# Products of zeros on TensorE in five waits of a fused two-block kernel: first attention, scan, norm of the mixer's output

## The chip, the cores and the metric

The kernel runs on one core of one Trainium2 chip. The metric is device time in microseconds (us) from launch to end, as the median of several executions. Five engines work side by side, each with its own instruction stream, and they hand work to each other through semaphores: TensorE (PE; its weight loads are shown as PEld), VectorE (DVE), ScalarE (ACT), GpSimd (POOL) and SyncE (SP), which issues the weight transfers.

## The reference, cut to what matters

Batch 1, 512 tokens of width 1024, all in float32. A first block of two layers (a gated mixer with a Fourier transform, then window attention over 512 tokens with 256 context keys) is followed by a second block (a state-space scan beside stick-breaking attention, an output product, a norm, and a feed-forward layer).

```python
# first block, second layer: window attention, 16 heads of 64, 4 query blocks of 128
s_win = einsum(qb, kb) * scale ; s_ctx = einsum(qb, k_ctx) * scale
p = sink_softmax(concatenate([s_ctx, s_win]), sink_b)
o = einsum(p, vals)
...
# second block: chunked scan, chunks of 128 over 16 meta tokens and 512 tokens
Acs = cumsum(Adt)                                # per head, within a chunk
seg = Acs[..., :, None] - Acs[..., None, :]
...
# output of the mixer, its norm, and the feed-forward layer
mix = concatenate([y_ssd, y_sb]) @ w_out
h = h + rms_norm_2(mix, mix_post_g)
xn = rms_norm_2(h, ffn_pre_g)
gu = xn @ w_up
```

## The kernel before, in words

Everything lies transposed: 128 features on the partitions, tokens along the free axis. Every weight matrix comes in slabs of 128 output features by 1024 input features. SyncE fetches a slab into a ring of two (`raw`), GpSimd splits it into a high and a low part (`w_hi`, `w_lo`, lines 754 and 756), and TensorE multiplies with three products for each 128 input features (`products`, lines 2293, 2294 and 2296: high by high, high by low, low by high). These products are most of TensorE's time. The order of the work on each engine is written out by hand; an engine waits only where a semaphore is awaited (`wait_ge`).

PSUM has eight banks, 512 float32 columns each: `gemm_ps` are banks 0, 1 and banks 2, 3; `pair_ps` are banks 4, 5 and banks 6, 7. `zeros` is a 128 by 128 tile that is filled at the start. A product of float32 operands (not of the split halves) stands in the trace as two matmul records, a transpose as one.

The three places that the change touches:

- **First attention** (lines 2578 to 2655). After the `gc` slabs, TensorE turns the values (line 2567), sums the modulation (line 2572), and then runs a software pipeline of `NS` = 32 steps plus 3 over `st`. `score(u)` makes the scores of one head and one query block (lines 2592 to 2601; it waits for the exponentials of unit u-2, line 2588, because two score buffers alternate). VectorE takes the maximum (lines 1783, 1785), ScalarE the exponential (line 1115), `turn_probs(u)` transposes the probabilities (line 2614), ScalarE copies them out (line 1128), and `values` multiplies them with the values (line 2638). In step 0 only the scores of units 0 and 1 are made. In step 1 comes `score(2)`, then `turn_probs(0)`, `score(3)`, `turn_probs(1)`.
- **Scan** (lines 2723 to 2797). `chunk_turn(0, 0)` transposes the first chunk (lines 2727 to 2730). VectorE scales it (lines 1996 to 2004) and raises `chunk_scaled`. Then `chunk` makes the cumulative sums (lines 2737, 2738), turns them into rows (line 2743), and does slab products of the `z` weights between the steps of the scan (`beside`, `z_chunks`).
- **Norm of the mixer's output** (lines 2967 to 3006). After the last product of the output matrix, VectorE adds the last part (line 2187), ScalarE squares it (line 1390) and VectorE adds the squares (line 1467). `sums_end` then clears five columns with a small product of zeros (line 2266), awaits the squares and sums them over the partitions by products with ones (line 2269). VectorE, ScalarE and VectorE make the reciprocal root (lines 2191, 1392, 1485), and `sums_rows` spreads it over the partitions (line 2277). VectorE then normalises, adds and prepares the operand of the feed-forward layer chunk by chunk (lines 2168, 2172, 2180, with ScalarE's line 1403), and the first `up` slab starts, with four transposes (line 2982) and two sums of squares (line 2992) behind each of its eight chunks; ScalarE squares (line 1413) and copies the transposes out (line 1399) between them.

Of the kernel before, what the change touches and what calls it, by code (L numbers as in the profile page):

```python
# [13 lines left out]
P = 128  # L14
# [139 lines left out]
def two_blocks(nc, x, c, ctx, c_ctx, norm_g, ada_w, ada_b, w_in_ab, v_norm_g, spatial_w, spatial_b,  # L154
# [5 lines left out]
    with stack:  # L160
# [6 lines left out]
        def size(shape):  # L167
            return (int(np.prod(shape[1:])) * 4 + 31) // 32 * 32

        def sb(name, shape, dt=F32):  # L170
            t = at(name, shape, cursor[0], dt)
            cursor[0] += size(shape)
            return t
# [15 lines left out]
        zeros = sb("zeros", [P, P])  # L189
# [15 lines left out]
        def plan(*items, start=None):  # L205
            at_ = stage0 if start is None else start
            made = []
            for name, shape, *dt in items:
# [20 lines left out]
                                     start=layer0)  # L229
# [3 lines left out]
                            start=layer0 + size([P, UV_EARLY, SX]))  # L233
# [7 lines left out]
            start=ring0 + size([P, ADA_RING, KH, ADA_W]) + size([P, 4 * ADA_B0 - 1]))  # L241
# [14 lines left out]
                                  start=layer0 + sum(size(item[1]) for item in att_plan[:8]))  # L256

        ada_ring1, = plan(("ada_ring1", [P, ADA_RING, KH, ADA_W]),
                          start=layer0 + sum(size(item[1]) for item in att_plan[:5]))
# [4 lines left out]
                                    start=layer0 + sum(size(item[1]) for item in att_plan[:5]))  # L264
        sq1, hp1 = plan(("sq1", [P, 3, SX]), ("hp1", [P, 3, SX]),
                        start=layer0 + 2 * size([P, KC, S]) + size([P, 4, SX]))
# [3 lines left out]
                            start=layer0 + size([P, Q_EARLY, S]))  # L270
# [7 lines left out]
                      start=layer0 + sum(size(item[1]) for item in att_plan[:5]) + size([P, KC, T2]))  # L278
# [3 lines left out]
                            start=stage0 + 2 * size([P, KC, T2]) + size([P, KC, TP]))  # L282
# [40 lines left out]
        def bank(b, n=1):  # L323
            return ps[:, 512 * b:512 * (b + n)]
# [37 lines left out]
        def all_evacuated(eng, name):  # L362

            last = BLOCK0[name] + SLABS[name] // PER[name]
            eng.wait_ge(s_evac[0], 1 + (last + 1) // 2)
            eng.wait_ge(s_evac[1], 1 + last // 2)
# [56 lines left out]
        def rstd_rows(name, c0, n):  # L423
            base = NORMS[name][2]
            return pair_ps[0][:, base + c0:base + c0 + n]
# [1833 lines left out]
        def _(pe):  # L2259
            mm = nc.tensor.matmul  # L2260

            def sums_end(name):

                k0, tiles, _, sq, _ = NORMS[name]
                o = pair_ps[1]
                mm(o[:, 0:len(tiles)], zeros[:, :], zeros[:, 0:len(tiles)], start=True, stop=True)
                pe.wait_ge(s["sq_used"], 8 * k0 + 8)
                for t, (c0, n) in enumerate(tiles):
                    ins = mm(o[0:n, t:t + 1], sq[:, 2, c0:c0 + n], ones[:, 0:1], start=False, stop=True,
                             skip_group_check=True)  # L2270
                ins.then_inc(s["ssq"], 1)

            def sums_rows(name):
                k0, tiles, _, _, _ = NORMS[name]
                pe.wait_ge(s["rstd"], k0 + 1)
                for t, (c0, n) in enumerate(tiles):
                    ins = mm(rstd_rows(name, c0, n), rstd[0:n, t:t + 1].to_broadcast([n, P]), ident[0:n, 0:n],
                             start=True, stop=True)
                ins.then_inc(s["rstd_rows"], 1)
# [25 lines left out]
            def gemm(name, hi, lo, segs, ready=None, cuts=((0, KC),), beside=None, odd_segs=None, each=None, between=None):  # L2305
# [6 lines left out]
                def body(i, ready=None):  # L2312
                    for jb in range(u):
                        b = b0 + jb

                        pe.wait_ge(s_evac[b % 2], 1 + b // 2 + (i if u == 2 else 0))
                        for h, (k0, kn) in enumerate(cuts):
                            j = jb * per + h
                            slot = (g0 + j) % 2

                            pe.wait_ge(s["split_half"], g0 + j + 1 + u * per * i)
                            products(gemm_ps[b % 2], hi, lo, w_hi[:, slot, :, :], w_lo[:, slot, :, :], kn, k0,
                                     odd_segs if odd_segs and jb else segs,
                                     h == 0, h == per - 1, ready=ready if jb == 0 else None,
                                     rest=g0 + j + 1 + u * per * i,
                                     each=each if ready and jb == 0 else None)
                            if between and h == 0:
                                between(i, jb)
# [4 lines left out]
                if n > u:  # L2333
                    with pe.Fori(1, n // u) as i:
                        body(i)

            def turn_cols(v, o):
                r = VEC_ROWS[v]
                nc.tensor.transpose(o[:, 0:r], vec_in[0:r, v, :], ident[0:r, 0:r]).then_inc(s["vec_turned"], 1)
# [180 lines left out]
            for h in range(4):  # L2520
                if h >= 2:
                    pe.wait_ge(s["ya_ready"], h - 1)
                for t in range(SX // P):
                    ins = mm(pair_ps[h % 2][:, t * P:(t + 1) * P], vt[:, t, h * P:(h + 1) * P], swT[:, h, :],
                             start=True, stop=True)
# [8 lines left out]
            def q_slab(n):  # L2534
                b, g = BLOCK0["q"] + n, SLAB0["q"] + n
                pe.wait_ge(s_evac[b % 2], 1 + b // 2)
                pe.wait_ge(s["split_half"], g + 1)
                return gemm_ps[b % 2], w_hi[:, g % 2, :, :], w_lo[:, g % 2, :, :], g + 1
# [15 lines left out]
            for n in range(Q_EARLY, KC):  # L2554
                o, w_h, w_l, split = q_slab(n)
# [14 lines left out]
            for a in range(ADA_L1):  # L2570
                for c_ in range(2):
                    ins = mm(bank(7)[:, 2 * a + c_:2 * a + c_ + 1], ada_acc1[:, 0, c_, a * P:(a + 1) * P], ones[:, 0:1],
                             start=True, stop=True)
# [44 lines left out]
            def sum_rows(st):  # L2618

                pe.wait_ge(s["recips"], st + 1)  # L2620
                if st >= 2:

                    pe.wait_ge(s["att_gate"], st - 1)
                nc.tensor.transpose(att_rows(st), recip[:, st % 4, :], ident[:, :]).then_inc(s["att_rows"], 1)

            def values(st):

                g, c2, n = STEPS[st]
                lo, nb = att_lat(n)
                tiles = [S // P, S // P + 1] + list(range(lo, lo + nb))  # L2630
                last = len(tiles) - 1
                pe.wait_ge(s["att_in"], 3 * g + 2)
                pe.wait_ge(s["p_copied"], 2 * st + 2)
                if att_lasts(2 * st + 2):
                    pe.wait_ge(s["p_last"], att_lasts(2 * st + 2))
                for b in range(last + 1):
                    for par in range(2):
                        ins = mm(att_out(st)[HEAD * par:HEAD * par + HEAD, :], v_st[:, g % 2, tiles[b], :],  # L2638
                                 pT[:, (2 * st + par) % PT_BUFS, b * P:(b + 1) * P], start=(b == 0), stop=(b == last))
                        if b == last:  # L2640
                            ins.then_inc(s["att_out"], 1)

            for st in range(NS + 3):
                if st < NS:
                    score(2 * st)
                if st >= 3:
                    values(st - 3)
                if 1 <= st <= NS:
                    turn_probs(2 * st - 2)
                if st < NS:  # L2650
                    score(2 * st + 1)
                if 2 <= st < NS + 2:
                    sum_rows(st - 2)
                if 1 <= st <= NS:
                    turn_probs(2 * st - 1)
# [12 lines left out]
            o = pair_ps[1]  # L2668
# [9 lines left out]
            for t, (c0, n) in enumerate(TILES_2):  # L2678
                ins = mm(PRE_ROWS[:, c0:c0 + n], pre_r[0:n, 4 + t:5 + t].to_broadcast([n, P]), ident[0:n, 0:n],
                         start=True, stop=True)  # L2680
            ins.then_inc(s["pre_rows"], 1)
            for t, (c0, n) in enumerate(TILES_X):
                ins = mm(FINAL_ROWS[:, c0:c0 + n], pre_r[:, t:t + 1].to_broadcast([P, P]), ident[:, :],
                         start=True, stop=True)
# [38 lines left out]
            def chunk_turn(i, j):  # L2723

                pe.wait_ge(s["chunk_in"], 2 * j + 2 + 4 * i)
                for k in range(KC):
                    nc.tensor.transpose(bank(2, 2)[:, k * P:(k + 1) * P], xst[j % 2][:, k, :], ident[:, :])
                for g in range(2):
                    nc.tensor.transpose(pair_ps[1][:, g * P:(g + 1) * P], xst[j % 2][:, KC + g, :], ident[:, :])
                nc.tensor.transpose(pair_ps[1][:, 2 * P:3 * P], dt_t[:, :], ident[:, :])\  # L2730
                    .then_inc(s["chunk_turned"], 1)
# [59 lines left out]
                ins.then_inc(s["ssd_state"], 1)  # L2791

            chunk_turn(0, 0)
            with pe.Fori(0, NT // 2) as i:
                for j in range(2):
                    chunk(i, j, True)
# [163 lines left out]
            for t, (c0, n) in enumerate(TILES_3):  # L2960
                ins = mm(rstd_rows("sbn", c0, n), mix_n[0:n, 25 + t:26 + t].to_broadcast([n, P]), ident[0:n, 0:n],
                         start=True, stop=True)
# [4 lines left out]
            for n, k in enumerate(MIX_ORDER):  # L2967
# [4 lines left out]
                        pe.wait_ge(s["mix_b"], k - 1)  # L2972
                mix_products(KC + n, 0, KC)
            pe.wait_ge(s["mix_a"], KC)
            sums_end("post")
            sums_rows("post")
            def turn_x_tok(k):

                if k:
                    pe.wait_ge(s["x_tok_taken"], k)  # L2980
                for t in range(S // P):
                    ins = nc.tensor.transpose(X_TOK_PS[:, t * P:(t + 1) * P],
                                              xT[:, k, META + t * P:META + (t + 1) * P], ident[:, :])
                ins.then_inc(s["x_tok_turned"], 1)
# [80 lines left out]
```

## Time and profile before

| what | value |
|---|---|
| median of 3 runs | 1650.12 us |
| lowest, highest run | 1646.32 us, 1650.59 us |
| profiled execution, its own time | 1649.12 us |
| its span, first to last instruction | 1647.3 us |
| PE busy | 1557.9 us (95%) |
| POOL busy | 898.8 us (55%) |
| DVE busy | 1038.3 us (63%) |
| mean granted clock of TensorE | 0.979 |

### The profile page before, as it was taken

How to read it: one execution, taken by the hardware profiler on the slowest of the kernel's cores; microseconds unless marked ns; L12 is line 12 of the kernel's file. 1: busy time of each engine (PE TensorE's matmuls, PEld its weight loads, DVE VectorE, ACT ScalarE, POOL GpSimd, SP SyncE). 2: the span in 40 equal slices, each digit the busy share in tenths (PEclk: the TensorE clock that was granted, in tenths of full speed). 3: DMA queues.
4: the chain of work that ended last, by engine and by line, in shares of the span. 5: the costliest groups of instructions: out<-in, count | busy, mean ns of one | idle time of the engine just before them, and what ended most of it. 6: DMA issues, size and time to landing. Idle time of an engine off the chain costs nothing.

```text
span 1647.3 us, 28932 instructions
## 1 busy us (share of the span) xinstructions
PE 1557.9 (95%) x10628; PEld 1355.0 (82%) x10628; DVE 1038.3 (63%) x1591; ACT 514.1 (31%) x1099; POOL 898.8 (55%) x838
## 2 busy tenths in 40 slices
PE   5999999999999999999988999999997999999997
PEld 3888877898878888998987878888996899898885
DVE  4599846479748867786767887774335656654001
ACT  4311012131146663333335555554114111111101
POOL 1454531566673408664427743444572777777774
PEclk9999999999999999999999999999998999999999
DMA  9337421222210003222111111111230333333332
GB/s 318 116 118 214 143 71 55 87 77 90 83 33 2 27 1 89 78 77 62 41 39 51 40 52 51 38 52 52 65 94 22 99 92 89 89 94 106 93 88 90
DMA packets 208567, 131.06 MB, mean 80 GB/s; under 512 B 5294, under 2 KB 194254, under 8 KB 208350
## 3 DMA queue, kind: packets, MB, share of 16 engines
q1 hardware_dynamic: 208478, 129.82, 26.5%
q8 instruction: 62, 1.02, 0.3%
q14 instruction: 27, 0.22, 0.0%
HBM read 127.71 MB, written 2.10 MB: 79 GB/s over the span
## 4 chain that ended last, share of the span: by engine, by line
PE 82%; DVE 10%; ACT 4%; issue 2%; DMA 1%; SPq 0%; DVEq 0%; ACTq 0%
PE ps L2293 21%; PE ps L2294 21%; PE ps L2296 21%; PE ps L2614 2%; PE ps L2638 2%; DVE sb_sum L2119 2%; PE ps L2931 1%; DVE op_lo L1510 1%; DMA ada_first<-in_ada_w 1%; PE ps L2907 1%; PE ps L2839 1%; PE ps L2601 1%; PE ps L2592 1%; PE ps L2499 1%; DVE hp L1499 1%
## 5 line engine op out<-in xcount | busy, mean ns | idle before, releaser
L754 POOL TENSOR_SCALAR w_hi<-raw 128x512 fp32r<-128x512 f32 x370 | 277.8, 751 | 644.9 <-PE ps L2296 247.6
L756 POOL TENSOR_TENSOR w_lo<-raw,w_hi 128x512 fp32r<-128x512 f32 x370 | 528.0, 1427 | 30.9
L2293 PE MATMUL ps<-xn_hi,w_hi 128*128 128x264 f32 (+1 forms) x800 | 236.5, 315 | 13.1 <-ACT xbc L1205 4.7
L2293 PE MATMUL ps<-op_hi,w_hi 128*128 128x512 f32 x608 | 215.5, 354 | 1.9 <-DVE op_lo L1510 1.7
L2294 PE MATMUL ps<-xn_lo,w_hi 128*128 128x264 f32 (+1 forms) x800 | 214.5, 288 | 0.0
L2294 PE MATMUL ps<-op_lo,w_hi 128*128 128x512 f32 x608 | 204.9, 354 | 0.0
L2296 PE MATMUL ps<-op_hi,w_lo 128*128 128x512 f32 x608 | 177.9, 352 | 0.0
L2293 PEld LDWEIGHTS ps<-xn_hi,w_hi 128*128 128x128 f32 x800 | 153.9, 192 | 26.9 <-issue 13.6
L2293 PE MATMUL ps<-u_hi,w_hi 128*128 128x258 f32 (+1 forms) x528 | 163.2, 323 | 5.7 <-DVE u_lo L2180 5.4
L2296 PE MATMUL ps<-xn_hi,w_lo 128*128 128x264 f32 (+1 forms) x800 | 164.1, 287 | 0.0
L2294 PE MATMUL ps<-u_lo,w_hi 128*128 128x258 f32 (+1 forms) x528 | 162.8, 321 | 0.0
L2294 PEld LDWEIGHTS ps<-xn_lo,w_hi 128*128 128x128 f32 x800 | 154.1, 193 | 6.0 <-issue 3.3
L2293 PEld LDWEIGHTS ps<-op_hi,w_hi 128*128 128x128 f32 x608 | 114.1, 188 | 34.6 <-issue 4.4
L2296 PE MATMUL ps<-u_hi,w_lo 128*128 128x258 f32 (+1 forms) x528 | 140.5, 321 | 0.0
L2294 PEld LDWEIGHTS ps<-op_lo,w_hi 128*128 128x128 f32 x608 | 114.3, 188 | 17.3
L2296 PEld LDWEIGHTS ps<-xn_hi,w_lo 128*128 128x128 f32 x800 | 126.4, 192 | 0.0
L2293 PEld LDWEIGHTS ps<-u_hi,w_hi 128*128 128x128 f32 x528 | 100.6, 190 | 14.3 <-issue 6.1
L1596 DVE SCALAR_TENSOR_TENSOR ada_acc<-ada_ring,cond,ada_acc 128x512 f32 (+1 forms) x112 | 107.7, 1028 | 1.8 <-DVE ada_acc L1596 1.6
L2294 PEld LDWEIGHTS ps<-u_lo,w_hi 128*128 128x128 f32 x528 | 100.3, 190 | 8.1
L2296 PEld LDWEIGHTS ps<-op_hi,w_lo 128*128 128x128 f32 x608 | 99.0, 188 | 7.2
L2296 PEld LDWEIGHTS ps<-u_hi,w_lo 128*128 128x128 f32 x528 | 87.3, 188 | 7.8
L2119 DVE TENSOR_TENSOR_SCAN sb_sum<-sb_relu,sb_neg 128x144 f32<-128x144 f32 (+4 forms) x72 | 77.6, 1078 | 0.1
(447 smaller groups left out, 3151.2 us busy)
## 6 DMA issues: line engine op xcount, KB each, us to landing
raw<-in_w_in SPq DMA_DIRECT2D x45, 512.0 KB, 3.8
raw<-in_w_up SPq DMA_DIRECT2D x44, 512.0 KB, 3.8
ada_ring<-in_ada_w SPq DMA_DIRECT2D x14, 1024.0 KB, 5.5
raw<-in_w_in_ab SPq DMA_DIRECT2D x20, 512.0 KB, 5.9
raw<-in_w_in_c SPq DMA_DIRECT2D x20, 512.0 KB, 3.8
ada_first<-in_ada_w SPq DMA_DIRECT2D x4, 2048.0 KB, 16.5
raw<-in_w_out SPq DMA_DIRECT2D x16, 512.0 KB, 3.8
raw<-in_w_down SPq DMA_DIRECT2D x16, 512.0 KB, 3.8
```

Of the source, the lines that this page charges most:

```text
L754: steps(nc.gpsimd.tensor_scalar(hi, r, 1.0, 0.0, ALU.mult, ALU.add))
L756: nc.gpsimd.tensor_tensor(lo, r, hi.bitcast(F32), ALU.subtract)\
L1499: ins = nc.vector.scalar_tensor_tensor(hp[:, k % 3, c0:c0 + n], src, gain, rstd_rows(name, c0, n), ALU.mult, ALU.mult)
L1510: ins = nc.vector.scalar_tensor_tensor(o, a, shift, h, ALU.add, ALU.subtract)
L1596: steps(nc.vector.scalar_tensor_tensor(acc(c_), w[:, k, :], by, acc(c_), ALU.mult, ALU.add))
L2119: steps(nc.vector.tensor_tensor_scan(total[:, nk - 1::-1], relu[:, nk - 1::-1], neg[:, nk - 1::-1], 0.0, ALU.add, ALU.add))
L2293: mm(o[:, 512 * b:512 * b + n], w_h[:, k, :], hi[:, k0 + k, c0:c0 + n], start=a, stop=False)
L2294: mm(o[:, 512 * b:512 * b + n], w_h[:, k, :], lo[:, k0 + k, c0:c0 + n], start=False, stop=False)
L2296: ins = mm(o[:, 512 * b:512 * b + n], w_l[:, k, :], hi[:, k0 + k, c0:c0 + n], start=False, stop=z)
L2499: mm(o[:, 0:S], pq[g % 2][:, t, r * P:(r + 1) * P], dft_seq[:, (2 * r + t) * S:(2 * r + t + 1) * S], start=(t + r == 0), stop=(t + r == 2))
L2614: ins = nc.tensor.transpose(bank(0, 2)[:, b * P:(b + 1) * P], p_sb[:, u % ATT_BUFS, 1 + b * P:1 + (b + 1) * P], ident[:, :])
L2638: ins = mm(att_out(st)[HEAD * par:HEAD * par + HEAD, :], v_st[:, g % 2, tiles[b], :], pT[:, (2 * st + par) % PT_BUFS, b * P:(b + 1) * P], ...
```

## The change

A helper issues n products of the 128 by 128 zeros with themselves into 128 columns of a bank that holds nothing needed. It is called five times: 6 products in the first attention between steps 0 and 1 (after a wait that the gating slabs have been taken out of their banks), 9 in the scan behind the first transposes, and in the norm 9 ahead of the sums, 3 between the sums and the rows, and 18 behind the rows. No other engine's stream is changed, and no result depends on the products.

```diff
+            def keep_busy(o, n):
+
+                for _ in range(n):
+                    mm(o[:, 0:P], zeros[:, :], zeros[:, :], start=True, stop=True)
+
...
             for st in range(NS + 3):
+                if st == 1:
+                    all_evacuated(pe, "gc")
+                    keep_busy(bank(0), 6)
                 if st < NS:
                     score(2 * st)
...
             chunk_turn(0, 0)
+            keep_busy(bank(4), 9)
             with pe.Fori(0, NT // 2) as i:
...
             pe.wait_ge(s["mix_a"], KC)
+            keep_busy(bank(4), 9)
             sums_end("post")
+            keep_busy(bank(0), 3)
             sums_rows("post")
+            keep_busy(bank(0), 18)
```

## Rows read from the trace of the kernel before

**Rows 1.** The page, chain that ended last: share of the span by engine.

```profile
PE 82%; DVE 10%; ACT 4%; issue 2%; DMA 1%; SPq 0%; DVEq 0%; ACTq 0%
```

**Rows 2.** Windows: us, busy us (instructions) by engine, granted clock, DMA share, GB/s.

```profile
473.84:480.67 6.83, 5.28 (x22) 4.79 (x22) 4.70 (x9) 2.92 (x7) 6.31 (x6) 0.50 0.00 1
753.74:757.15 3.41, 3.41 (x18) 3.41 (x18) 0.00 (x0) 0.40 (x2) 0.07 (x1) 0.50 0.56 151
1231.61:1245.26 13.65, 7.49 (x33) 7.09 (x34) 8.63 (x15) 4.54 (x8) 1.72 (x2) 0.50 0.14 40
```

**Rows 3.** Timeline of the first attention: start, us, engine, line, operation [idle before, releaser].

```profile
475.19 0.58 PE L2592 MATMUL ps<-k_st,q_st 128*128 128x256 f32 x1 [1.31 <-ACT p_sb L1115]
...
477.08 0.83 DVE L1783 TENSOR_REDUCE sm<-ps 128x1 f32<-128x641 f32 x1 [1.98 <-PE ps L2601]
...
479.64 1.09 PE L2614 MATMUL ps<-ident,p_sb 128*128 128x128 f32 x4 [0.25 <-ACT pT L1128]
...
481.60 0.83 DVE L1783 TENSOR_REDUCE sm<-ps 128x1 f32<-128x641 f32 x1 [0.75 <-PE ps L2601]
...
484.11 0.74 PE L2614 MATMUL ps<-ident,p_sb 128*128 128x128 f32 x5 [0.68 <-ACT pT L1128]
...
485.48 0.69 DVE L1783 TENSOR_REDUCE sm<-ps 128x1 f32<-128x513 f32 x1 [0.24 <-PE ps L2601]
```

**Rows 4.** Timeline of the scan's start.

```profile
753.15 0.40 PE L2737 MATMUL ps<-adt,tri 128*128 128x16 f32 x2 [2.23 <-DVEq L2004]
...
754.99 1.91 PE L2743 MATMUL ps<-ident,acs 128*128 128x128 f32 x8
```

**Rows 5.** Timeline of the norm of the mixer's output.

```profile
1228.71 0.28 PE L2266 MATMUL ps<-zeros 128*128 128x5 f32 x2
...
1231.65 1.99 PE L2269 MATMUL ps<-ones,sq 128*4 128x1 f32 x10 [2.65 <-DVE sq L1467]
...
1234.36 2.59 PE L2277 MATMUL ps<-ident,rstd 4*128 4x4 f32 x10 [0.72 <-DVE rstd L1485]
...
1242.35 0.55 PE L2293 MATMUL ps<-u_hi,w_hi 128*128 128x258 f32 x1 [5.41 <-DVE u_lo L2180]
...
1244.14 0.62 ACT L1413 ACTIVATE sq<-xT 128x516 f32<-128x516 f32 x1
...
1244.88 0.59 ACT L1399 COPY x_tok<-ps 128x512 f32<-128x512 f32 x1
```

**Rows 6.** Timeline of TensorE, like operations at other places of the kernel.

```profile
259.81 2.84 PE L2524 MATMUL ps<-swT,vt 128*128 128x128 f32 x24
...
345.57 1.50 PE L2269 MATMUL ps<-ones,sq 128*128 128x1 f32 x12 [0.17 <-DVE sq L1467]
...
665.83 1.48 PE L2679 MATMUL ps<-ident,pre_r 16*128 16x16 f32 x10
...
760.26 1.03 PE L2743 MATMUL ps<-ident,acs 128*128 128x128 f32 x8
```

**Rows 7.** Windows around those four places (columns as in rows 2).

```profile
345.40:347.20 1.80, 1.63 (x14) 1.64 (x15) 0.11 (x1) 0.66 (x3) 1.64 (x2) 1.00 0.58 164
665.00:668.00 3.00, 3.00 (x26) 2.83 (x25) 0.65 (x2) 0.30 (x1) 0.00 (x0) 1.00 0.58 168
259.50:262.50 3.00, 3.00 (x27) 2.91 (x25) 2.06 (x4) 0.83 (x1) 0.00 (x0) 1.00 0.02 5
760.40:761.40 1.00, 1.00 (x12) 1.00 (x10) 1.00 (x2) 0.07 (x1) 0.00 (x0) 1.00 0.00 0
```

**Rows 8.** Chain of waits of the first `up` slab: start, us, what.

```profile
1247.15 0.64 ACT sq L1413
1247.78 0.48 ACT x_tok L1399
1248.31 0.66 PE ps L2982 x4
1248.96 0.89 PE ps L2992 x4
```

## The prediction

> **What bounds the kernel now.** I read the chain of work that ended last first: TensorE holds 82% of it, and GpSimd, which splits the weights, does not stand in it at all [rows 1]. So TensorE's pace sets the end, and time saved on it early should reach the end, as long as weights and other engines keep up. Next I read the granted clock. In three stretches around the changed lines it stood at 0.50, that is 1.2 GHz instead of 2.4: 6.83 us in the first attention, 3.41 us at the scan's start, 13.65 us in the norm [rows 2]. Ahead of each lies a wait of TensorE, and the timelines show for how long and on whom: 1.31 us on ScalarE's exponential [rows 3]; 2.23 us on VectorE's scaling [rows 4]; and in the norm 2.65 us on the sum of squares, 0.72 us on the reciprocal root and 5.41 us on the operand of the feed-forward layer [rows 5]. Last I looked for the same operations at full clock elsewhere [rows 6], and made sure of the clock there [rows 7]. The change puts work into these waits. If it keeps the clock at 1.00, the gain is the difference between the low and the full price of what is on the path; if a product outlasts its wait, that is a cost.
>
> **The price of a product of zeros.** The nearest row is a run of 12 float32 products of 128 by 128 with 128 columns (24 records) at full clock: 2.84 us, or 0.237 us each [rows 6, 7]. Six take 1.42 us, nine 2.13, three 0.71, eighteen 4.26. At the low clock, eight row transposes took 1.91 us [rows 4] against 1.03 us at full clock [rows 6], a factor of 1.85: a product is then 0.44 us, six 2.6, three 1.3, eighteen 7.9. No DMA and no other engine's instruction is added. What is queued behind the products is TensorE's own next step, in each place one that has to wait anyhow.
>
> **First attention.** TensorE ends the scores of step 0 at 473.88 (475.19 less the wait of 1.31) [rows 3], and the clock had fallen at 473.84 [rows 2]. The six products come behind these scores, so in this execution they come too late to stop the fall. They run low for 2.6 us, to 476.5, and hold back score(2), free at 475.19, by 1.3 us: a loss. In return the clock may come back earlier, since TensorE is then busy from 473.9 on. What a low stretch costs here: score(2) to the maximum took 1.89 us (475.19 to 477.08), by the factor 1.85 a saving of 0.87; turn_probs(1) and the next scores took 1.96 us (479.64 to 481.60) against 1.37 at 484.11 to 485.48: 0.59 [rows 3]. Together 1.5 us. I take the whole place at 0: about as much is lost in front as is won behind. Ends: 1.3 us slower, if the clock comes back no earlier; 1.5 us faster, where an execution has its fall later than the scores, so that the six products run at full clock inside the wait.
>
> **Scan.** The last transpose ends at 750.92 (753.15 less 2.23) [rows 4]. Nine products at full clock end at 753.05, 0.1 us before VectorE lets TensorE on: no cost, and if the price is 0.02 higher each, 0.1 us. The fall came at 753.74 [rows 2], behind this wait, so here the products come before it. In the low stretch TensorE was busy for all of 3.41 us [rows 2]: at full clock half of that, 1.7 us, is saved. VectorE's and ScalarE's next steps hang on these products, so they move with them. Ends: 0, if the clock falls all the same, and 1.7.
>
> **Norm.** Nine products start behind the clearing product at 1228.99 at the latest and end by 1231.12; the squares come at 1231.65 [rows 5]. Cost 0, covered by VectorE's and ScalarE's work with 0.5 us to spare. Kept at full clock, the ten sums cost 1.25 us (12 took 1.50 [rows 6]) instead of 1.99 [rows 5]: 0.74 saved. Three products take 0.71 us inside a wait of 0.72: nothing, or 0.1. The ten row products take 1.48 us [rows 6] instead of 2.59 [rows 5]: 1.11 saved. Eighteen products take 4.26 us inside a wait of 5.41 that VectorE sets: nothing, with 1.1 us to spare. The first `up` products then run at full clock, but little of that counts. ScalarE's first copy began at 1244.88, behind low transposes; but ScalarE itself had ended its square only at 1244.76 (1244.14 and 0.62) [rows 5], so it can gain 0.1 us. From there on the chunk loop goes round through ScalarE's square and copy and TensorE's transposes and sums, 2.67 us a chunk at full clock [rows 8], and is what is late next. I take 0.1; ends 0 and 1.45 (half of the 2.91 us from 1242.35 to 1245.26). Norm: 0.74 + 1.11 + 0.1 = 1.95 us.
>
> **The sum.** 0 + 1.7 + 1.95 = 3.65 us. For the profiled execution (span 1647.3, own time 1649.12, that is 1.0 below the median of 1650.12) this gives 1645.5. But the three runs differ by 4.3 us, from 1646.32 to 1650.59, with one and the same program, so part of the low clock does not stand at a fixed place. In an execution without the scan's fall that place gives 0, and with a fall behind the sums the norm gives 1.11 + 0.1: 1.2 us in all. Between 1.2 and 3.65 I take 3.1, nearer to the end that the trace shows, from the median: 1647.0.
>
> The Trainium skill, "TensorE: Matmul & The Clock Gate", Part 1, says that the change of clock isn't tied to the kernel's start, so that one kernel has differing numbers of slow matmuls from run to run. By that rule the three places would not all fall where rows 2 have them in each run; one trace can't show it, but the spread of the runs agrees with it, and so it stands behind the discount.
>
> **Rivals.**
> Falls elsewhere: a median execution loses less in these places than the profiled one, and the attention's loss of 1.3 us stays. For it: the spread of the runs, and the attention's fall 0.04 us ahead of the new products. Against it: three low stretches of 23.89 us in all [rows 2]. Gain 1.2 less 1.3, about nothing: 1650.0.
>
> All three whole: the attention's fall comes later in most executions and is stopped. 1.5 + 1.7 + 1.95 = 5.15 us: 1645.0. Against it: the place of the fall in rows 2.
>
> Slower: zeros don't hold the clock. Then the price is paid at the low clock where the wait is short. Attention 1.3; scan 0, as the nine still run before the fall; in the norm the three take 1.3 instead of 0.72, so 0.6, and the eighteen take 7.9 instead of 5.41, so 2.5, all of it on TensorE's path to the first `up` product. 4.4 us: 1654.5. What decides is the clock when the three products start: low, and this is the outcome. For it: no row shows a stretch of zeros alone. Against it: the clock rose at 757.15 and 1245.26, at the end of stretches of work of other small operations [rows 2].
>
> On zeros the Trainium skill, "TensorE: Matmul & The Clock Gate", Part 1, says that operands of zeros don't trip the peak-current limiter, which is another mechanism than the gate. If the gate looked at the data too, the outcome would be the slower one; no row here decides it.
>
> Hidden anyway: TensorE comes earlier to weights that aren't split. GpSimd stands nowhere in the chain [rows 1], so this gets no chance of its own.
>
> **How the numbers follow.** A measurement of this kernel can tell about 0.3%, 5 us, from no change. Forecast (a gain of 1.2 to 4.9 us) 0.66; falls elsewhere 0.10; all three whole 0.17; slower 0.07, of which over half is past 5 us with the spread of the runs. The range reaches from the whole gain with half of the rows' remaining bound on top (5.15 + 1.45, about 1643.5) to the second case with 1.3 us of spread (1651.3); outside are the slower case and a part of the whole one. Faster by over 0.3%: 0.18; within: 0.77; slower: 0.05.
>
> **What would show it.** Right: granted clock 1.00 from 750 to 760 and from 1228 to the first `up` slab; ten sums in about 1.25 us and ten row products in about 1.5; score(2) in the attention later than before, with a shorter low stretch. Wrong: any of the five groups with products of 0.44 us; TensorE without idle time between the eighteen and the first `up` product; or these stretches at 1.00 and the span no shorter.

## The result, and the profile after

The changed kernel is faster: ratio 0.9962 to the kernel before, with a 95% interval of 0.9954 to 0.9970 over 20 runs of each. The medians are 1639.84 us after (1636.40 to 1646.02) and 1646.22 us before (1643.28 to 1650.59). The ratio is worth 6.3 us, 4.9 to 7.6. The prediction had 1647.0 us and 3.1 us of gain, counted from a median of three runs, 1650.12, that 20 runs did not bear out. The profiled execution after took 1641.85 us (span 1640.1, clock 0.987).

The windows of the profile after, on the three places [rows 2 show the same places before]: us, busy us (instructions) of PE, PEld, DVE, ACT, POOL, granted clock, DMA share, GB/s.

```profile
473.80:480.60 6.80, 5.45 (x42) 4.83 (x41) 4.02 (x11) 4.00 (x9) 6.27 (x6) 1.00 0.00 1
750.90:754.40 3.50, 3.50 (x31) 3.50 (x31) 0.61 (x2) 1.98 (x3) 0.03 (x1) 1.00 0.56 149
1225.30:1228.70 3.40, 3.34 (x28) 3.16 (x29) 0.36 (x3) 0.21 (x1) 1.75 (x2) 1.00 0.06 17
1234.10:1239.20 5.10, 4.62 (x22) 4.11 (x23) 5.10 (x9) 2.94 (x5) 0.00 (x0) 0.68 0.00 0
```

The clock is 1.00 in the attention, at the scan's start and through the sums and rows of the norm. In these three places only one low stretch is left, in the first `up` slab behind the eighteen products: 3.4 us, and 0.68 in the mean of that row. The timeline of the profile after, with the products of zeros on line 2340 (two records each):

```profile
473.66 1.50 PE L2340 MATMUL ps<-zeros 128*128 128x128 f32 x12
475.12 0.39 PE L2597 MATMUL ps<-k_st,q_st 128*128 128x256 f32 x1
...
476.24 0.83 DVE L1783 TENSOR_REDUCE sm<-ps 128x1 f32<-128x641 f32 x1 [1.20 <-PE ps L2606]
...
480.27 0.83 DVE L1783 TENSOR_REDUCE sm<-ps 128x1 f32<-128x641 f32 x1 [1.41 <-PE ps L2606]
...
747.87 2.17 PE L2340 MATMUL ps<-zeros 128*128 128x128 f32 x18
750.27 0.40 PE L2745 MATMUL ps<-adt,tri 128*128 128x16 f32 x2 [0.23 <-DVEq L2004]
...
751.54 1.03 PE L2751 MATMUL ps<-ident,acs 128*128 128x128 f32 x8
...
1222.42 2.17 PE L2340 MATMUL ps<-zeros 128*128 128x128 f32 x18
...
1225.36 1.18 PE L2269 MATMUL ps<-ones,sq 128*4 128x1 f32 x10 [0.65 <-DVE sq L1467]
...
1226.39 0.91 PE L2340 MATMUL ps<-zeros 128*128 128x128 f32 x6
...
1227.25 1.47 PE L2277 MATMUL ps<-ident,rstd 4*128 4x4 f32 x10
1228.56 4.18 PE L2340 MATMUL ps<-zeros 128*128 128x128 f32 x36
...
1234.13 0.36 PE L2293 MATMUL ps<-u_hi,w_hi 128*128 128x258 f32 x1 [1.39 <-DVE u_lo L2180]
```

Against the rows of before: the six attention products ran at full clock, 1.50 us, and score(2) was not late. From there to the maximum of unit 2 it is now 1.12 us (475.12 to 476.24) instead of 1.89, and to the maximum of unit 4 5.15 us (475.12 to 480.27) instead of 6.41 [rows 3]. In the scan the wait of 2.23 us has shrunk to 0.23, and eight row transposes take 1.03 us instead of 1.91 [rows 4]. In the norm the sums take 1.18 us instead of 1.99, the rows 1.47 instead of 2.59, and the wait of 5.41 us has 1.39 us left [rows 5].

To compare executions I measured three places in each trace, from the starts of records. Attention: from the first turned values (line 2567 before) to the 61st record of the value products (line 2638). Scan: from the first turned chunk (line 2727) to the first product of the chunk's output (line 2781). Norm: from the last product of the output matrix to the last sum of squares of the first `up` slab (line 2992). The two stretches between them hold only lines that the change leaves alone.

| kernel (one profile each) | attention | to the scan | scan | to the norm | norm |
|---|---|---|---|---|---|
| before | 28.87 | 251.95 | 21.36 | 457.66 | 35.50 |
| after | 27.57 | 250.43 | 19.80 | 455.83 | 34.52 |
| e1, attention only | 27.56 | 250.43 | 21.37 | 457.68 | 35.55 |
| e2, scan only | 29.13 | 251.92 | 19.79 | 455.95 | 35.58 |
| e3, norm only | 29.02 | 251.89 | 21.38 | 457.87 | 33.27 |
| e4, one column | 29.26 | 251.91 | 21.39 | 455.60 | 37.06 |
| e5, wider | 27.57 | 248.86 | 19.79 | 454.13 | 33.27 |
| e6, doubled | 28.84 | 251.93 | 21.30 | 455.81 | 36.74 |
| e7, without the eighteen | 29.02 | 251.92 | 19.79 | 455.55 | 34.50 |
| e8, without the scan's | 29.03 | 250.91 | 21.40 | 455.75 | 34.06 |
| e9, two more in front | 29.04 | 248.92 | 19.77 | 455.74 | 33.89 |
| e10, without the attention's | 29.18 | 251.90 | 19.79 | 454.27 | 34.32 |
| e11, widest | 27.57 | 248.91 | 19.78 | 454.61 | 34.02 |
| e12, 1.4 us of delay | 28.85 | 251.69 | 21.40 | 458.30 | 36.77 |
| e13, 0.7 us of delay | 28.86 | 249.45 | 19.77 | 455.74 | 34.42 |

In the two profiles, before and after, the three places give 1.30 + 1.56 + 0.98 = 3.84 us, and the stretches between them another 1.52 + 1.83 = 3.35 us. That second sum is what the experiments had to explain. The granted clock differs there too, though the change has no product in these stretches. Windows of the kernel before (first two) and after, in the stretch to the scan and in the stretch to the norm:

```profile
655.00:715.00 60.00, 55.50 (x429) 54.86 (x428) 50.91 (x65) 20.55 (x34) 37.89 (x33) 0.94 0.28 78
840.00:880.00 40.00, 32.41 (x242) 29.49 (x241) 25.26 (x41) 19.27 (x31) 18.20 (x16) 0.83 0.15 41
...
655.00:715.00 60.00, 55.49 (x441) 54.86 (x441) 52.46 (x67) 20.10 (x32) 39.18 (x34) 0.97 0.26 71
840.00:880.00 40.00, 32.89 (x267) 30.37 (x268) 25.99 (x48) 22.47 (x41) 19.06 (x16) 0.91 0.15 41
```

Two low stretches of 3.4 us each became one in the first window, and 13.7 us of low clock became 6.8 in the second.

### The profile page after: what moved, and what is told of

It is laid out like the page before. It is cut to its first block, busy times and chain, and to the rows that moved or that the text cites. A ratio compares the mean times of both kernels' runs of the same rounds, so it can differ in the third digit from the quotient of the medians.

```text
span 1640.1 us, 29113 instructions
## 1 busy us (share of the span) xinstructions
PE 1560.5 (95%) x10718; PEld 1359.1 (83%) x10718; DVE 1035.7 (63%) x1591; ACT 514.1 (31%) x1099; POOL 900.1 (55%) x838
## 3 DMA queue, kind: packets, MB, share of 16 engines
q8 instruction: 63, 1.03, 0.3%
## 4 chain that ended last, share of the span: by engine, by line
PE 82%; DVE 10%; ACT 4%; issue 2%; DMA 1%; SPq 0%; DVEq 0%; ACTq 0%
PE ps L2293 22%; PE ps L2294 21%; PE ps L2296 21%; PE ps L2619 2%; DVE sb_sum L2119 2%; PE ps L2643 2%; PE ps L2940 1%; DMA ada_first<-in_ada_w 1%; PE ps L2848 1%; PE ps L2916 1%; PE ps L2606 1%; PE ps L2597 1%; PE ps L2504 1%; DVE op_lo L1510 1%; PE ps L2433 1%
```

## The experiments

Times are medians; ratios are to the kernel before on the same chip, with 95% intervals. The ratio on record is not the quotient of the two medians, and kernels that ran on different chips are better compared by their ratios.

**One place alone: e1, e2, e3.** The edits remove calls from the change, for e1 these, for e2 and e3 in the same way.

```diff
             chunk_turn(0, 0)
-            keep_busy(bank(4), 9)
...
-            keep_busy(bank(4), 9)
             sums_end("post")
-            keep_busy(bank(0), 3)
             sums_rows("post")
-            keep_busy(bank(0), 18)
```

e1, attention only. 

> Only the six products of the first attention. Theory (each place saves by itself what its low stretch cost): 0.9 to 1.5 us shorter than before; where the profile has the clock at 1.00 behind the first scores, score(2) to the maximum of unit 4 takes about 1.4 us less than the 6.4 us of before (475.19 to 481.60). Rival of the prediction (the products come behind the fall and run low): score(2) 1.3 us late, nothing gained, within 0.5 us of before. Scan and norm as before: a low stretch of about 3.4 us at the scan's start, and ten sums or ten row products at the low price (1.99 and 2.59 us).

e2, scan only. 

> Only the nine products of the scan. Theory: 1.5 to 1.7 us shorter than before, no low stretch at the scan's start, the wait of 2.23 us shrinks to about 0.2. Rival (the fall stands there in only some executions): 0.8 us on the mean, or nothing in the profile if the kernel before has no fall there in that execution.

e3, norm only. 

> Only the three groups of the norm (9, 3, 18). Theory: ten sums in about 1.2 us, ten row products in about 1.5, and 1.9 us less from the last output product to the first product of the up slab (13.6 us before); 1 to 2.2 us shorter in all, less where the clock falls behind the eighteen. Rival (the saving is hidden by ScalarE and VectorE): below 0.5 us.

e1: 1645.12 us, 1.0004 (0.9991 to 1.0017); e2: 1643.90 us, 0.9991 (0.9978 to 1.0004); e3: 1644.80 us, 0.9994 (0.9984 to 1.0004), against 1646.67 before. By their intervals none of the three can be told from no change, so the times alone settle nothing on a single place. The three ratios together are worth 1.8 us, less than the 6.3 of the change, but each has an interval of about 2 us to either side. The traces say more. Each place is shorter where its products stand and unchanged where they don't: attention 27.56 us in e1 against 29.02 to 29.13 in e2 and e3, scan 19.79 in e2 against 21.37 and 21.38, norm 33.27 in e3 against 35.55 and 35.58. The rival for the norm (hidden by ScalarE and VectorE) falls. So do those for the attention and the scan in these executions.

**What of a product holds the clock: e4.**

```diff
-                    mm(o[:, 0:P], zeros[:, :], zeros[:, :], start=True, stop=True)
+                    mm(o[:, 0:1], zeros[:, :], zeros[:, 0:1], start=True, stop=True)
```

> All five groups with the same number of products and the same weights, but one moving column in place of 128. A product of one column was paced by its weight loads at about 0.23 us for two records (sixteen records took 1.84 us), so the groups last about as long as those of the change, with hardly any column moving. Theory (moving columns hold the clock): low stretches at the three places as in the kernel before and the time within 1.5 us of it. Rival (any stream of instructions and weight loads holds the clock): clock 1.00 at the three places and the whole gain of the change, about 6 us.

1646.75 us, 1.0010 (0.9996 to 1.0023): no gain. The timeline of e4, the nine, nine, three and eighteen products of one column:

```profile
747.47 2.07 PE L2340 MATMUL ps<-zeros 128*128 128x1 f32 x18
749.87 0.39 PE L2745 MATMUL ps<-adt,tri 128*128 128x16 f32 x2 [0.33 <-DVEq L2004]
...
1223.38 2.06 PE L2340 MATMUL ps<-zeros 128*128 128x1 f32 x18
1226.31 1.18 PE L2269 MATMUL ps<-ones,sq 128*4 128x1 f32 x10 [0.65 <-DVE sq L1467]
1227.35 0.81 PE L2340 MATMUL ps<-zeros 128*128 128x1 f32 x6
...
1230.29 7.68 PE L2340 MATMUL ps<-zeros 128*128 128x1 f32 x36
```

and the windows of e4 on the three places (columns as above):

```profile
470.70:477.50 6.80, 6.55 (x30) 6.11 (x31) 4.22 (x8) 3.08 (x8) 6.22 (x7) 0.52 0.00 1
750.60:754.00 3.40, 3.40 (x18) 3.40 (x18) 0.00 (x0) 0.74 (x2) 0.00 (x0) 0.53 0.55 154
1228.50:1235.30 6.80, 6.80 (x34) 6.78 (x34) 4.77 (x8) 1.63 (x3) 0.00 (x0) 0.51 0.27 77
```

Nine products last 2.07 us, as long as with 128 columns (2.17 us after), and the wait behind them is as well filled. Yet the clock is low at all three places, and the eighteen, at the low clock, outlast their wait. So TensorE being occupied, with weight loads and instructions, is not enough; the columns make the difference, zeros though they are. (e4 takes away the moving columns and the columns written to PSUM together; which of the two counts is not shown.) The rival of the prediction that zeros don't hold the clock falls with e1 to e3.

**The price of a product and the size of the covers: e6.** The loop of the helper runs `2 * n` times.

> Every group of the change doubled (12, 18, 18, 6, 36 products). Theory (0.235 us a product at full clock, and the covers that the profile after shows: none left in the attention, 0.2 us in the scan, 0.65, 0 and 1.4 in the norm): 1.4 + 1.9 + 1.5 + 0.7 + 2.8 = 8.3 us above the change, about 1648. Rival (products of zeros overlap with what follows): less than 4 us above the change.

1646.94 us, 1.0000 (0.9985 to 1.0014): the doubled products give back the whole gain, 7.1 us above the median of the change (6.3 by the ratios), where 8.3 was expected. The timeline of e6:

```profile
471.84 2.84 PE L2340 MATMUL ps<-zeros 128*128 128x128 f32 x24
474.44 0.36 PE L2597 MATMUL ps<-k_st,q_st 128*128 128x256 f32 x1
...
748.84 4.18 PE L2340 MATMUL ps<-zeros 128*128 128x128 f32 x36
752.86 0.29 PE L2745 MATMUL ps<-adt,tri 128*128 128x16 f32 x2
...
1232.95 8.20 PE L2340 MATMUL ps<-zeros 128*128 128x128 f32 x72
1240.91 0.36 PE L2293 MATMUL ps<-u_hi,w_hi 128*128 128x258 f32 x1
```

No wait is left ahead of the next step in any group: TensorE runs from the products into it. By place it is 1.27 us in the attention (28.84 against 27.57) where 1.4 was expected, 1.50 in the scan where 1.9 was, and 2.22 in the norm (36.74 against 34.52) where 5.0 was. In the norm the groups do cost 4.3 us up to the first `up` product (16.17 us against 11.84 from the last output product), but the first `up` slab then makes up 2.1 (20.57 us against 22.69): no low clock is left there, which alone gives 21.44 us in e3. For the rest it is likely that VectorE has meanwhile prepared more chunks; no run separates this.

**The eighteen: e7.** The call behind the rows is taken out.

> The change without the eighteen products behind the row products. Theory (the chunk loop of the first up slab goes at ScalarE's pace, so its low clock costs little): sums and rows as after (1.2 and 1.5 us), a low stretch over the first up products, and the first up slab within 0.5 us of the 21.4 to 22.7 us seen so far; time within 0.7 us of the change. Rival (the eighteen are needed): 1.5 us or more above the change.

1640.45 us, 0.9961 (0.9946 to 0.9976): within 0.6 us of the change. The timeline and a window of e7:

```profile
1229.33 1.47 PE L2277 MATMUL ps<-ident,rstd 4*128 4x4 f32 x10
1236.21 0.55 PE L2293 MATMUL ps<-u_hi,w_hi 128*128 128x258 f32 x1 [5.41 <-DVE u_lo L2180]
```

```profile
1234.10:1240.90 6.80, 4.69 (x21) 4.72 (x22) 6.80 (x12) 4.52 (x7) 0.00 (x0) 0.51 0.00 0
```

The wait of 5.41 us is whole again, and the low stretch of 6.8 us behind it costs no more than the 3.4 us of the profile after: the norm takes 34.50 us in e7 and 34.52 after. Where no low stretch is left (e3, e5) it takes 33.27. So the eighteen are worth up to 1.2 us, and in the median nothing that shows.

**One place left out: e8 and e10.** The scan's nine are taken out in e8, the attention's six in e10.

> The change without the nine products of the scan. Theory (places add up): the scan's start takes 21.4 us again instead of 19.8, and the time is about 1.6 us above the change, 1641 to 1642.5. Open point: from the scan to the norm the three profiles without scan products and a low scan start took 457.7 us, the two with them 455.9, and one with one-column products 455.6. If the scan's low stretch lengthens the later ones, it is 457.7 here and the loss is 3.4 us (1643.5); if that was chance, either value may come.

> The change without the six products of the attention. Theory (places add up, and the six save 1.5 us in about three executions of five): 0.6 to 1.5 us above the change, attention 28.9 to 29.3 us. Rival (the six gain nothing on the mean, as the prediction had it): within 0.4 us of the change, 1639.5 to 1641.

e8: 1643.42 us, 0.9977 (0.9965 to 0.9989); e10: 1642.62 us, 0.9974 (0.9959 to 0.9988). Both lie 2.8 to 3.6 us above the change's median, 2.0 to 2.5 by the ratios, where their places lose 0.9 (e10) and 1.6 (e8). But their intervals overlap that of the change (0.9954 to 0.9970), so the times alone do not rule out that the six gain nothing; what speaks against it is the place itself, 29.18 us in e10 and 27.57 in the profile after. On the point left open in e8, a low scan start went with 455.75 us to the norm, not 457.7, so this profile does not explain a loss beyond the place.

e8 also shows the case that the prediction had worked out for the attention. Its timeline:

```profile
471.82 2.76 PE L2340 MATMUL ps<-zeros 128*128 128x128 f32 x12
474.24 0.56 PE L2597 MATMUL ps<-k_st,q_st 128*128 128x256 f32 x1
...
475.61 0.82 DVE L1783 TENSOR_REDUCE sm<-ps 128x1 f32<-128x641 f32 x1 [2.58 <-PE ps L2606]
```

Here the clock had fallen ahead of the six; they ran low, 2.76 us, and score(2) came late. The place took 29.03 us, the same as without products: a loss in front and the same behind, as forecast. But after, e1 and e5 show it at 27.6, and only e7 and e8 at 29.0.

e10 shows the norm with a fall between the three products and the rows:

```profile
1228.41 0.91 PE L2340 MATMUL ps<-zeros 128*128 128x128 f32 x6
1229.27 2.53 PE L2277 MATMUL ps<-ident,rstd 4*128 4x4 f32 x10
1231.59 4.75 PE L2340 MATMUL ps<-zeros 128*128 128x128 f32 x36
```

The ten rows cost 2.53 us again, and in e8 and e9, with the same groups, 2.25 and 2.09: the products of the norm don't always hold the clock.

**Earlier work in the attention: e9.**

```diff
-            pe.wait_ge(s["vtok_ready"], 2)
             all_evacuated(pe, "gc")
+            keep_busy(bank(0), 2)
+            pe.wait_ge(s["vtok_ready"], 2)
```

> The change, and two more products in the attention ahead of the first scores, behind the one-column sums, where TensorE waits 0.57 us. In the five profiles with six products the place (from the first turned values to the sixtieth value product) took 27.6 us where the clock held (three) and 29.0 where it had fallen ahead of the products (two), the same as without products (28.9 to 29.3, four profiles). Theory (the six come too late in some executions, and earlier work would hold the clock): 27.6 us in this profile and up to 0.6 us less than the change on the median. Rival (the fall does not depend on this half microsecond): either value, no change of the median.

1638.71 us, 0.9952 (0.9934 to 0.9971), not to be told from the change. The attention took 29.04 us: the clock had fallen all the same. The theory that two products in front prevent it falls in this execution.

**More waits of the same kind: e5 and e11.** e5 adds three groups and four products in the norm, e11 also the two of e9 and eight between one-column sums.

```diff
+                if n == 7:
+                    keep_busy(bank(6), 11)
                 xbc_slab(n, xn_hi, xn_lo, ready=OP_DONE["y1"] if n == XBC_EARLY + 1 else None)
...
+                if not more:
+                    keep_busy(bank(4), 9)
                 beside(2 if more else 0, 5)
...
+            keep_busy(bank(2), 5)
             pe.wait_ge(s["ssd_used"], NT + 1)
...
-            keep_busy(bank(0), 18)
+            keep_busy(bank(0), 22)
```

> The change, with eleven more products ahead of the slab that waits 3.1 us for ScalarE's copy in the conv part (low stretch of 3.4 us from 703.3 after), nine in the last scan chunk's wait of 2.4 us, five in the wait of 1.4 us ahead of the stick-breaking part (low stretches from 843.3 and 867.2), and 22 instead of 18 in the norm. Theory (each low stretch behind a wait costs by itself about half its length where TensorE is the bound): 1.5 to 1.7 us less at each of the three new places, 4 to 6 us less than the change, about 1635. Rival (what is saved there is lost to the next wait): within 1 us of the change, 1639 to 1641.

> The wider version with the two products ahead of the attention's scores, and four products behind each of the first two of three groups of one-column sums ahead of the stick-breaking norm (a low stretch of 6.8 us from 1148.1 in the wider version). Those eight cover no wait: 1.9 us of cost. Theory (half of 6.8 us of TensorE-bound work comes back): 1.5 us less than the wider version, about 1635. Rival (their price eats the gain, or the clock falls all the same): 1636.5 to 1638.5.

e5: 1636.59 us, 0.9937 (0.9919 to 0.9955), 3.3 us less than the change's median and 4.1 by the ratios, at the lower end of the 4 to 6 expected and beyond the rival. The windows of e5 around the new groups and the norm:

```profile
698.00:706.00 8.00, 7.35 (x62) 7.16 (x61) 7.74 (x9) 3.60 (x6) 4.48 (x4) 1.00 0.37 108
838.00:846.00 8.00, 7.64 (x64) 7.43 (x63) 3.21 (x4) 2.11 (x3) 0.00 (x0) 1.00 0.24 68
858.00:864.80 6.80, 4.59 (x26) 3.60 (x25) 6.10 (x18) 3.80 (x12) 5.82 (x5) 0.78 0.28 77
1221.00:1240.00 19.00, 16.97 (x125) 14.78 (x124) 15.35 (x25) 9.54 (x17) 1.26 (x1) 1.00 0.10 28
```

Two of the three new places hold full clock; ahead of the stick-breaking part the clock still falls. e11: 1638.55 us, 0.9941 (0.9917 to 0.9964): not to be told from e5, though its median is the rival's case. In its profile the eight products that cover no wait eat what they bring: 6.8 us of low clock are left in the stretch to the norm, against 10.2 in e5, and the stretch is no shorter (454.61 and 454.13 us). By its median e5 is the fastest version here.

**Between the places: e12 and e13.** Six and three products are put into the kernel before, at a place where TensorE has no wait.

```diff
+            for _ in range(6):
+                mm(bank(4)[:, 0:P], zeros[:, :], zeros[:, :], start=True, stop=True)
             xbc_slab(0, xp_hi, xp_lo, ready=20, of="xg_lo")
```

> The kernel before with six products of zeros between the attention's output product and the conv part, where TensorE has no wait and full clock: 1.4 us of pure delay. The stretch from the sixtieth value product of the attention to the first turned chunk of the scan took 251.9 us in all five profiles without attention products, and 250.4, 250.4, 250.9, 248.9, 251.9, 251.9 in the six with them, though no line in it differs. Theory (its low clock stretches hang on where the program stands against the clock's own moments, and the attention's saving shifts that): with the delay the stretch takes about 251.8, the added 1.4 us included, a low stretch near 660 us is gone, and the time is within 0.7 us of before. Rival (chance, or something else that the products do): 253.3 us, and 1.4 us slower than before.

> The same with three products, 0.7 us of pure delay. Theory: this puts the program where two profiles with a late attention stood (stretch of 250.9 and 248.9 us): 249.6 to 251.6 us with the delay included, one or two low stretches near 660 and 705 us gone, and 0.3 to 2 us faster than before. Rival: 252.6 us, all low stretches there, and 0.7 us slower than before.

The stretch to the scan took 251.69 us in e12 and 249.45 in e13, each with its delay in it: about as the theory had it, and 1.6 and 3.2 us below what the rival had. First the timeline and a window of the kernel before, where the clock fell at 661.6 us, then the windows of e13:

```profile
659.18 1.05 PE L2673 MATMUL ps<-ones,sq_y 128*128 128x1 f32 x8
660.16 1.19 PE L2673 MATMUL ps<-ones,sq 128*16 128x1 f32 x10
...
660.00:664.00 4.00, 4.00 (x27) 3.96 (x27) 1.71 (x7) 0.30 (x1) 3.35 (x4) 0.70 0.47 132
```

```profile
660.00:664.00 4.00, 4.00 (x35) 3.96 (x35) 1.53 (x7) 0.47 (x2) 3.46 (x4) 1.00 0.42 126
...
700.00:704.00 4.00, 0.90 (x8) 0.68 (x6) 3.92 (x5) 1.92 (x3) 2.92 (x3) 1.00 0.47 133
704.00:708.00 4.00, 4.00 (x33) 4.00 (x34) 3.93 (x5) 0.63 (x1) 1.79 (x2) 1.00 0.16 43
```

Around 660 us TensorE has no wait at all (4.00 us busy in 4.00): what precedes the fall in the kernel before is a run of one-column sums. In e13 the same sums and the same wait around 702 us (0.90 us of work in 4.00) pass at full clock, and even the scan's start held (19.77 us) with no product there. So a microsecond's delay went with other falls in these executions; one profile of each kernel does not show that the delay decided it, all the more as the profile of e13 is its fastest run of eleven and that of e12 its slowest (1652.03 us). The medians don't gain: e12 1645.97 us, 1.0001 (0.9992 to 1.0011), e13 1646.74 us, 1.0009 (1.0000 to 1.0018). The interval of e12, 1.3 us faster to 1.8 slower, holds the theory's 0.7 us and the rival's 1.4; for e13 the theory's 0.3 to 2 us faster did not come, and the rival's 0.7 us slower fits.

## Why the prediction was wrong

The mechanism was right: products of zeros that come before the fall keep the clock at 1.00 through waits, and the price of the low stretches came back. The size was off, by a factor of two.

**The step that failed is the sum: it has no term for the work between the places.** 0 + 1.7 + 1.95 counts the three places and nothing else; the lines in between, which the change leaves alone, were put at nothing without a reason. The places gave 4.0 us, near the 3.65 of that sum, and the gain is 6.3: about 2.3 us came from between them (below). Two smaller steps failed beside it. The attention, taken at 0, gave 0.9. And the discount, "Between 1.2 and 3.65 I take 3.1", took off 0.55 us because it read the spread of three runs as a sign that the low stretches of the three places stand elsewhere in a median execution. They don't. Without products of 128 columns, the place was low in seven of seven profiles for the attention, in six of seven for the scan, in all six for the norm (e4 with its one-column products in each). The spread goes with low clock all the same, but for the larger part elsewhere: the work ahead of the attention, the same in every kernel, took 465.1 to 469.9 us in the fifteen profiles, with 6.8 to 17.1 us of low clock in it. The rival "falls elsewhere" gets the same answer. The time of 1647.0 missed by another 3.9 us, as the base of three runs, 1650.12, stood that much above the median of 20, 1646.22.

**Attention, taken at 0: mis-sized.** The case worked out is real (e7, e8), but it was read off one fall, 0.04 us ahead of the new products. In three of five profiles with the six (after, e1, e5, e7, e8), the clock held and the place saved 1.5 us; the mean of the five, 28.15, is 0.9 below the 29.0 of before, e2, e3 and e10. That was the upper end, named and given to a rival. That the price of 1.5 fits is partly luck: the 1.96 and 1.37 us set against each other are not the same work (maxima over 641 and 513 columns), and the profile after has 1.47 for the first (478.80 to 480.27).

**Scan, 1.7: right.** 1.58 us, with 19.77 to 19.80 us in seven profiles with the nine at their number, and no cost, though the cover had only 0.2 us to spare.

**Norm, 1.95: right in its parts in the profile after, and too high in the mean.** Sums 1.18 us (1.25 forecast), rows 1.47 (1.48), covers of 0.65, 0 and 1.39 us left (0.5, 0 and 1.1): from the last output product to the first `up` product 11.84 us instead of 13.77. (The nine stand ahead of the clearing product, at 1222.42 and 1224.42, and not behind it; that changes no cost.) Missing was that the clock can still fall behind or between the groups. In the profile after, 1.0 of the 1.9 us is lost again in the first `up` slab, where the low stretch now lies (22.69 us against 21.73 before); in e8, e9 and e10 the rows ran low. The place took 33.27 to 34.52 us in the five profiles with all three groups (after, e3, e8, e9, e10), mean 34.0, against 35.5 in before, e1 and e2. That is a gain of 1.5 us.

**A term that wasn't there.** 0.9 + 1.6 + 1.5 = 4.0 us, against 6.3 (4.9 to 7.6) measured. The rest lies between the places. To the scan the six profiles with attention products, without extra groups ahead of the scan (after, e1, e6 to e9), have a mean of 250.8 us; without (before, e2, e3, e4, e10) it is 251.9, five times alike. To the norm it is 455.5 with the scan's products (after, e2, e6, e7, e9, e10) and 456.9 without (before, e1, e3, e4, e8). Their length in an execution goes with the low clock in them. To the scan it was 251.9 us with 6.8 us of low clock, 250.4 with 3.4 and 248.9 with none (e8, 250.91 with 6.8, is the exception; e12 and e13 fit once their delay is taken off). To the norm it was 457.7 to 458.3 us with 20.5 us of low clock (before, e1, e3, e12), 455.5 to 456.0 with 13.7 (after, e2, e4, e6 to e9, e13) and 454.1 to 454.3 with 10.2 (e5, e10).

The times of all runs agree that the gain is one of clock. In the 101 runs of the kernel before that went with the experiments, 10 us more of low clock (from the mean granted clock, 0.976 to 0.986) went with 2.9 us more of time. The 20 runs of the change have a mean clock of 0.9885 and those 101 of 0.9814, which is 23 us less of low clock; at that price it is worth 6.9 us, an estimate, near the 6.3 measured. By the profiles about 20 of the 23 us lie in the three places, so not all that the profiles show in between need be there in the mean. Why less low clock falls on lines that the change leaves alone stays open: e12 and e13 show that the falls there can move, but not that a delay moves them, and it did not pay in the median.

**Falls that differ from run to run.** The Trainium skill, "TensorE: Matmul & The Clock Gate", Part 1, was cited for numbers of slow matmuls that differ from run to run. The traces agree for the edge of a place (29.0 or 27.6 us in the attention, with the same six products). They don't agree with what I made of it: without products of 128 columns the low clock came in 19 of 20 cases at the three places. The same section's remark on operands of zeros is on the current limiter; for the clock, e1 to e4 show that zeros count as work when 128 columns of them move.

## What to carry to other kernels

Read the granted clock around each wait of TensorE, not only the wait: behind waits of 1.3 us (attention) and 2.2 us (scan) the low clock cost another 1.5 us or so each. Products into an unused bank gave that back for nothing where they began before the clock fell and ended inside the wait. They need 128 columns, not just instructions, and where they outlast the wait each costs about 0.2 us (six more in the attention of e6: 1.27 us). Look for low clock in the stretches that a change leaves alone, too. Take the base and the gain from more than three runs and one trace when the effect is of the size of the spread.

## What the runs showed of the hardware that I had not expected

A float32 product of 128 by 128 weights with one moving column is as long as one with 128 columns (nine in 2.07 and 2.17 us), and yet the clock told them apart. The clock also fell where TensorE had no wait, right behind 18 records of one-column sums (before, 661.6 us). And in the execution of e13, with a delay of 0.7 us in dense work, those sums and two later waits, the scan's start among them, lost no clock, while the median of its runs did not improve.
